# An RWKV-7 time-mix stage: reordered chunk work on TensorE, ScalarE and VectorE, and gate products over 32 rows in place of 128

## The diff under test

On VectorE the sums and the centring of the last quarter of the values (`value_sums(3)`, `centre_values(3)`) go one level further back, the centring behind `start_turned`, and `gated_bonus(0)` goes behind the first two variances. On TensorE the products of chunks 2 and 3 and of the tail come in another order. On ScalarE `copy_u(3)` goes behind the two deviations. The 32-row part of the gate is split and multiplied over 32 partitions, where it was 128 with zeros, and the filling with zeros goes. The idle products ahead of the output projection are 8 in place of 3.

```diff
-        values_summed = {1: 3, 2: 6, 3: 10}
+        values_summed = {1: 3, 2: 6, 3: 11}
-        y_state_summed = {1: 7, 2: 11, 3: 14}
+        y_state_summed = {1: 7, 2: 10, 3: 14}
...
-            nc.scalar.activation(gt_hi, lw[:, 2, :], ACT.Copy).then_inc(S["rw_lw"], 1)
+            nc.scalar.activation(gt_hi[0:32], lw[0:32, 2, :], ACT.Copy).then_inc(S["rw_lw"], 1)
...
             late_squares(2)
-            copy_u(3)
             deviation(0)
             deviation(1)
+            copy_u(3)
             gate(1)
...
-            nc.vector.memset(lw[:, 2, :], 0.0)
...
-            nc.vector.tensor_tensor(gt_lo, lw[:, 2, :], gt_hi.bitcast(F32), ALU.subtract).then_inc(S["rw_lwlo"], 1)
+            nc.vector.tensor_tensor(gt_lo[0:32], lw[0:32, 2, :], gt_hi[0:32].bitcast(F32), ALU.subtract).then_inc(S["rw_lwlo"], 1)
...
             for n_ in range(1, len(LEVELS)):
-                if n_ == 2:
+                if n_ == 3:
                     value_sums(3)
-                if n_ == 3:
-                    centre_values(3)
                 if n_ == 4:
                     for q in range(2):
                         start_turned(1, q)
+                    centre_values(3)
                 level(0, n_)
...
-            gated_bonus(0)
             next_state(2)
             variance(0)
             variance(1)
+            gated_bonus(0)
...
-                    w = (slice(None), L2 % SPLIT, slice(D + at, D + at + P))
-                    mm = three_passes(o, whi[w], wlo[w], gt_hi, gt_lo, True, False, True)
+                    w = (slice(0, 32), L2 % SPLIT, slice(D + at, D + at + P))
+                    mm = three_passes(o, whi[w], wlo[w], gt_hi[0:32], gt_lo[0:32], True, False, True)
...
-            u_from_values(3)
+            gates(0)
             u_solve(2)
-            gates(0)
             eng.wait_ge(s("rw_bk"), 8)
             eng.wait_ge(s("rw_yn"), 4)
             turned(bv, 0, BONUS_BANK[0])
             y_early(2)
             state_from_u(2)
             y_late(2)
+            u_from_values(3)
             u_from_state(3)
+            eng.wait_ge(s("rw_tnew"), at_level(1, len(LEVELS) - 1, 1) + 1)
+            gates(1)
+            u_solve(3)
             eng.wait_ge(s("rw_gate"), 1)
             turned(bv, 1, BONUS_BANK[1])
-            eng.wait_ge(s("rw_gated"), 1)
-            turned(bv, 2, BONUS_BANK[2])
-            u_solve(3)
-            eng.wait_ge(s("rw_tnew"), at_level(1, len(LEVELS) - 1, 1) + 1)
-            gates(1)
             y_early(3)
             y_late(3)
             eng.wait_ge(s("rw_z"), 3)
             gates(2)
+            eng.wait_ge(s("rw_gated"), 1)
+            turned(bv, 2, BONUS_BANK[2])
             eng.wait_ge(s("rw_gate"), 2)
             gates(3)
...
-            idle_constants(3, 7)
+            idle_constants(8, 7)
```

## The program it belongs to

```python
def _rwkv7_step(state, inp):
    r_t, w_t, k_t, v_t, a_t, b_t = inp
    sa = jnp.einsum('bhvk,bhk->bhv', state, a_t)
    state = (state * w_t[:, :, None, :] + sa[..., None] * b_t[:, :, None, :]
             + v_t[..., None] * k_t[:, :, None, :])
    return state, jnp.einsum('bhvk,bhk->bhv', state, r_t)

def _rwkv7_time_mix(h, mu, w_r, w_k, w_v, w0, w1, w2, a0, a1, a2, g1, g2,
                    k_k, k_a, r_k, ln_w, ln_b, w_o, v_first, v_mix):
    xx = _token_shift(h) - h
    xr, xw, xk, xv, xa, xg = [h + xx * mu[i] for i in range(6)]
    r, k, v = xr @ w_r, xk @ w_k, xv @ w_v
    w = -jax.nn.softplus(-(w0 + jnp.tanh(xw @ w1) @ w2)) - 0.5
    a = jax.nn.sigmoid(a0 + (xa @ a1) @ a2)
    g = jax.nn.sigmoid(xg @ g1) @ g2          # g1 is 1024 x 160, so g2 has 128 + 32 rows
    ...                                        # kk, k and decay per head
    state0 = jnp.zeros((b, RWKV_HEADS, HEAD_DIM, HEAD_DIM), f32)
    _, ys = lax.scan(_rwkv7_step, state0, xs)
    y = ys.transpose(1, 0, 2, 3)
    mean = jnp.mean(y, axis=-1, keepdims=True)
    var = jnp.mean(jnp.square(y - mean), axis=-1, keepdims=True)
    y = ((y - mean) * lax.rsqrt(var + GN_EPS)).reshape(b, s, d) * ln_w + ln_b
    bonus = jnp.sum(rh * kh * r_k, axis=-1, keepdims=True) * vh
    y = (y + bonus.reshape(b, s, d)).astype(h.dtype)
    return (y * g) @ w_o, v_first
```

## The kernel as it stood

| | before |
|---|---|
| median of 3 runs | 1279.88 us (1278.75 to 1282.15) |
| the profiled execution's own time | 1279.88 us |
| its span in the trace | 1278.0 us |
| busy: PE / DVE / ACT / POOL | 1253.1 / 526.0 / 599.8 / 747.5 us |
| chain that ended last, by engine | PE 90%, DVE 5%, ACT 2%, issue 1%, POOL 1% |
| granted TensorE clock, mean | 0.997 |

### One profiled run, no edit

The page is one execution under the profiler, slowest core; times in us unless marked ns, Lnnn a source line. Parts: engine busy times, 40 slices in busy tenths (PEclk is TensorE's granted clock), DMA queues, the critical chain, the costliest instruction groups (busy, mean ns, idle before and its releaser), DMA issues.

```text
span 1278.0 us, 22688 instructions
## 1 busy us (share of the span) xinstructions
PE 1253.1 (98%) x9448; PEld 1094.8 (86%) x9448; DVE 526.0 (41%) x808; ACT 599.8 (47%) x786; POOL 747.5 (58%) x190
## 2 busy tenths in 40 slices
PE   8999999999999999999999999999998899999998
PEld 7888888888898888899998888877888898888887
DVE  4233324643533333242433333347677745333333
ACT  7444434323364444485455444444232445644443
POOL 3988860112169888765458888820015333788885
PEclk9999998999999999999999999999999999999999
DMA  7555562224245555554144555533342012555552
GB/s 303 202 197 188 182 212 102 84 99 167 97 164 199 197 183 184 199 191 158 68 164 165 198 197 183 184 126 111 144 174 101 4 37 80 185 197 198 195 183 81
DMA packets 30586, 200.74 MB, mean 157 GB/s; under 512 B 3376, under 2 KB 5296, under 8 KB 6832
## 3 DMA queue, kind: packets, MB, share of 16 engines
q1 hardware_dynamic: 27776, 195.39, 42.8%
q10 hardware_dynamic: 2736, 4.26, 1.0%
HBM read 197.55 MB, written 2.10 MB: 156 GB/s over the span
## 4 chain that ended last, share of the span: by engine, by line
PE 90%; DVE 5%; ACT 2%; issue 1%; POOL 1%; DMA 0%; SPq 0%; POOLq 0%; DVEq 0%
PE psum L335 24%; PE psum L337 12%; PE psum L326 9%; PE psum L328 9%; PE psum L327 9%; PE psum L968 8%; PE psum L981 5%; POOL wlo L3038 1%; PE psum L2689 1%; PE psum L2594 1%; PE psum L2705 1%; PE psum L1971 1%; PE psum L1970 1%; PE psum L583 1%; DMA raw<-stream 0%
## 5 line engine op out<-in xcount | busy, mean ns | idle before, releaser
L3038 POOL TENSOR_TENSOR wlo<-raw,whi 128x2048 fp32r<-128x2048 f32 (+1 forms) x154 | 708.6, 4605 | 409.2 <-ACT whi L296 392.2
L335 PE MATMUL psum<-f_both,whi 128*128 128x512 f32 x1408 | 492.2, 393 | 0.9 <-DVE wlo L681 0.9
L296 ACT ACTIVATE whi<-raw 128x2048 fp32r<-128x2048 f32 x153 | 293.0, 1915 | 240.8 <-PE psum L337 169.4
L337 PE MATMUL psum<-f_both,wlo 128*128 128x256 f32 x1408 | 393.9, 280 | 0.0
L335 PEld LDWEIGHTS psum<-f_both,whi 128*128 128x128 f32 x1408 | 264.4, 188 | 59.6 <-DVE wlo L681 1.5
L337 PEld LDWEIGHTS psum<-f_both,wlo 128*128 128x128 f32 x1408 | 264.6, 188 | 1.5
L326 PE MATMUL psum<-whi,ahi 128*128 128x512 f32 x352 | 137.5, 391 | 0.3 <-POOL wlo L3038 0.3
L328 PE MATMUL psum<-whi,alo 128*128 128x512 f32 x352 | 137.1, 389 | 0.0
L327 PE MATMUL psum<-wlo,ahi 128*128 128x512 f32 x352 | 137.0, 389 | 0.0
L891 DVE TENSOR_TENSOR psum<-psum,arena 128x512 f32<-128x512 f32 x43 | 30.1, 699 | 241.8 <-ACT arena L607 241.7
L968 PE MATMUL psum<-arena,raw 128*128 128x256 f32 x480 | 111.4, 389 | 0.0
(11 more groups left out here) (389 smaller groups left out, 1447.1 us busy)
## 6 DMA issues: line engine op xcount, KB each, us to landing
raw<-stream SPq DMA_DIRECT2D x182, 1024.0 KB, 4.9
con<-consts SPq DMA_DIRECT2D x1, 1184.0 KB, 13.1
x<-x_in SPq DMA_DIRECT2D x1, 1024.0 KB, 5.2
raw<-stream SPq DMA_DIRECT2D x2, 512.0 KB, 6.6
kept_x<-x ACTq DMA_DIRECT2D x1, 1024.0 KB, 3.9
x<-kept_x ACTq DMA_DIRECT2D x1, 1024.0 KB, 4.8
out<-x SPq DMA_DIRECT2D x4, 256.0 KB, 2.0
arena<-gm_w_s ACTq DMA_DIRECT2D x1, 512.0 KB
```

The source lines that it names most:

```text
L296: nc.scalar.activation(whi[:, slot, :], raw[:, c % RAW, :], ACT.Copy).then_inc(high_made, 1)
L335: nc.tensor.matmul(psum[:, bank, :].rearrange("p (a n) -> p a n", a=2), whi[w], f_both[:, :, k, :], start=k == 0, stop=False, skip_group_c ...
L337: return nc.tensor.matmul(psum[:, bank, 0:TOK], wlo[w], f_hi[:, k, :], start=False, stop=k == KT - 1, skip_group_check=True)
L3038: nc.gpsimd.tensor_tensor(part(wlo[:, slot, :]), part(raw[:, c % RAW, :]), part(whi[:, slot, :]).bitcast(F32), ALU.subtract)\
```

## Expected

A serial chain of TensorE products released by ScalarE or VectorE was taken to bound the stage, with TensorE nearly gapless behind, so shifts arrive whole: 1279.9 + 4.1 + 0.1 = 1284.1 us, 8 in 10 between 1280.4 and 1287.6 us.

## Measured

The kernel now needs 0.65% more time.

| | before | changed |
|---|---|---|
| median (runs, range) | 1279.88 us (5, 1278.45 to 1282.15) | 1287.94 us (5, 1287.27 to 1289.59) |
| the profiled execution's own time | 1279.88 us | 1288.09 us |
| its span in the trace | 1278.0 us | 1286.3 us |

The ratio is 1.0065, with a 95% interval of 1.005 to 1.008: 8.06 us slower, and above the range of the prediction.

A forecast was written before the change was run, and what follows sets the result against it.

The forecast's parts named there:

- The wait: TensorE held ahead of `u_from_values(0)` until `centre_values(3)`, now behind `start_turned`: begins about 4.5 us later, net shift +4.1 us.
- The clock: A TensorE gap of 4 to 5 us could lower its clock, 1.00 in all stretches here; counted only in the range's upper end.
- The 32 rows: Gate products in the tail: smaller rows and dropped filling save almost nothing, since product time goes by columns.
- The rest of the tail: Tail up to the output projection: values about 0.9 us earlier, but idle products end last; tail +0.1 us.
- the new order: Tail: transposes leave the path to `y_late(3)`, gate products fill the 0.51 us wait of `u_solve(3)`; about -0.9 us in all.
- the eight idle products: Ahead of the projection: about 3.9 us, 2.4 us more than three, against 1.16 us of wait there; they end last.

## Afterwards

### Why the prediction was wrong

The main cause of the 8.06 us is the centring of the last quarter of the values, moved on VectorE behind the four operations of `start_turned`. TensorE waits for its semaphore before `u_from_values(0)`, the first products of the first chunk; it now waited 4.51 us there and then ran at the lower of its two clocks, 1.2 GHz, for more than 6 us. With only this move made in the kernel before, the time was 1288.08 us against 1280.36; with only this move taken out of the changed kernel, it was 1282.05 us in place of 1287.94.

**The wait: right, one length by luck.** The prediction read from the semaphore count that TensorE would be held about 4.5 us, and that 4.1 us of it would reach the chain behind, because the first product of the second block had already waited 0.67 us for VectorE. The trace shows 4.51 us, and that later wait shrank only to 0.39 us, so 0.28 us were absorbed. With the wait for the centring filled by idle products, which leaves the delay and takes the clock out, the inversion was 4.22 us longer than with the centring put back. But the prediction counted all four operations of `start_turned` like the first, at 0.65 us, and in the trace of before the third and fourth took 1.81 and 1.65 us, beside an operation of GpSimd. With these lengths the wait would have been some 2.1 us longer (an estimate from these rows). They took 0.69 us each in the changed kernel, where GpSimd, itself held up by the wait, stood idle. The prediction does not say this, so the length came out right without a reason.

**The clock: the step that failed.** The prediction knew that a gap of 4 to 5 us was longer than the others, but the sum left the clock at 1.00, "as an upper risk" only, since it was 1.00 in all stretches around the change. None of those followed a wait of more than about 2 us, so they did not bear on this one. Elsewhere the trace of before did hold a fall: 0.50 from 210 to 216 us. It began while TensorE worked through 32 products of 8 columns each, with no wait above 0.56 us in the 10 us ahead. The trace of the changed kernel shows 0.50 from 1003 to 1008 us and 0.59 from 1008 to 1010, and groups of 1.86, 3.66 and 1.61 us in place of 1.1, 2.0 and 1.1. With eight idle products in the wait the clock stayed at 1.00, and the stretch was 2.86 us shorter, so the fall comes from what TensorE did in the wait and not from the data or the place. The Trainium skill, "TensorE: Matmul & The Clock Gate", section "HAM oscillation — how this bites in real kernels", describes this: a wait between bursts of products sets the clock back, and the next burst starts at half rate. The trace agrees, with the clock at 0.50 from 1003 to 1008 us.

**The 32 rows: the second step that failed.** The prediction put the gate products over 32 rows at nothing, since product time goes by columns. One product does take the same (0.28 us over 32 and over 128 rows), but the twelve of a group alternate between 128 and 32 rows, and each change puts 0.20 us between two starts, with 0.22 us behind it, where it is 0.12 us without a change. A group takes 2.18 us in place of 1.62. With the rows put back to 128 in the kernel without the moved centring, the time fell from 1282.05 to 1279.99 us. So the smaller operand cost about 2 us. That the time is lost at the change of row count is shown by the starts; what in TensorE holds it up is not, and no run has 32 rows without such changes.

**The rest of the tail: nearly nothing, as said, but by other amounts.** The new order was to bring the values forward by 0.9 us, and the eight idle products were to take that back and leave +0.1 us. With 128 rows and the centring put back, only the order and the idle products remain: the time was that of before (ratio 1.0000, 0.9991 to 1.0009). The trace of that run has the first low part of the values, which the projection waits for, only 0.42 us earlier (58.17 us behind the second block's first product, against 58.59). The idle products do end last, and the projection starts 0.23 us later (59.65 against 59.42 us), as foreseen. The stage nevertheless ends 0.43 us earlier, by a path that the prediction did not have. In the kernel before, the projection stood still once more, for the low part of its weights from GpSimd:

```profile
1079.26 0.39 PE L326 MATMUL psum<-whi,hhi 128*128 128x256 f32 x1 [0.58 <-POOL wlo L3038]
```

With the new order GpSimd starts on these weights 0.43 us earlier (67.11 against 67.54 us), and the wait is gone. No run has the new order with three idle products, so what the five more cost is not shown.

**The sum.** The prediction had 4.1 + 0.1 = 4.2 us. The traces give 4.22 for the wait, 2.86 for the clock, 1.94 for the rows (79.76 - 77.82 us of the tail's stretch) and -0.43 for the rest, 8.6 us in all, against 8.06 us of the medians. The wait alone had the right size; the clock and the rows, both left out of the prediction's sum, cover the 3.9 us that it lacked. Single profiles hold more than these four: the fall near 975 us (0.65 us, not shown to be the change's) and 0.22 us in the tail stay outside the sum.

### What to carry to other kernels

Before an operation is moved to a later place on one engine, look up which semaphore it raises and who stands still for that count: here 0.76 us of work, moved behind 2.8 us of other work, cost 7.7 us on another engine. When a forecast wait on TensorE is longer than any in the trace, price it twice, once for its length and once for the products behind it at the lower clock: here 4.2 and 2.9 us. Look for such a price in the whole trace and not only around the change. Making an operand smaller did not make a product cheaper where the columns stayed (0.28 us), and alternating two row counts made a group of twelve dearer (2.18 us against 1.62).

### What was not expected of the hardware

- Alternating products over 128 and 32 rows start 0.20 to 0.22 us apart at a change, against 0.12 us in a run of one form. The weight loads themselves are alike, as the groups by form show (mean ns last):

```profile
L323 PEld LDWEIGHTS psum<-ahi,whi 128*128 128x128 f32 x8 | 1.5, 187 | 0.7
...
L323 PEld LDWEIGHTS psum<-ahi,whi 32*128 32x128 f32 x8 | 1.4, 181 | 1.1
```

  187 against 181 ns. The Trainium skill, "TensorE: Matmul & The Clock Gate", section "LDWEIGHTS (loading the stationary operand)", states that a load of 32 rows takes as long as one of 128; these rows agree. The cost lies between the products: the idle time ahead of the first load of each set is 0.7 and 1.1 us over the eight of each form, where it was 0.2 us over all sixteen in the kernel before.
- A wait of 2.01 us, with little work around it, was followed by a fall of the clock near 975 us in five of the six profiles (before, changed and four experiments), and by none in that of the kernel before; with the centring put back, the inversion was 0.65 us longer than before. In the kernel before the clock fell at another place, to 0.50 from 210 to 216 us, with no wait above 0.56 us in the 10 us ahead.
- Two operations of VectorE over 128x512 values took 1.81 and 1.64 to 1.65 us in the three profiles in which an operation of GpSimd ran beside them, and 0.69 us in the three in which it did not. No run changes this alone, so the cause is not shown.
